# Two HGRN2 products moved from VectorE to GpSimd in a two-block transformer kernel

**Profiler page.** One profiled execution on the slowest core, in us unless ns is written; L12 is line 12 of the kernel. 1 busy time (PEld: TensorE's weight loads), 2 busy tenths in 40 slices (PEclk: granted clock), 3 DMA queues, 4 the chain that ended last, 5 costly groups with the idle time before them and its releaser, 6 DMA issues.

```text
span 3066.7 us, 45780 instructions
## 1 busy us (share of the span) xinstructions
PE 2982.3 (97%) x18258; PEld 2610.0 (85%) x18258; DVE 2356.7 (77%) x2826; ACT 1817.0 (59%) x2208; POOL 126.8 (4%) x71
## 2 busy tenths in 40 slices
PE   8999999999899999999999999999999999999998
PEld 7887788887688899999888999987888888888886
DVE  6667677988766767566767675668999999999998
ACT  4447445443444556564444565638777877877876
POOL 0010000004200101010001010100000000000000
PEclk9999999999999999999999999999999999999999
DMA  5553454553355544435555444458999999999996
GB/s 208 191 206 114 182 180 176 186 186 109 110 186 202 197 153 164 156 138 188 184 192 181 160 154 157 141 201 334 359 362 357 363 353 357 371 357 359 371 354 240
DMA packets 98984, 700.75 MB, mean 228 GB/s; under 512 B 11248, under 2 KB 11760, under 8 KB 15344
## 3 DMA queue, kind: packets, MB, share of 16 engines
q1 hardware_dynamic: 98800, 698.21, 61.9%
HBM read 693.97 MB, written 1.05 MB: 227 GB/s over the span
## 4 chain that ended last, share of the span: by engine, by line
PE 90%; DVE 6%; ACT 2%; issue 1%; DMA 0%; SPq 0%; DVEq 0%; ACTq 0%
PE ps L1087 65%; PE ps L1058 12%; PE ps L1066 6%; DVE weight_low L882 1%; PE ps L3588 1%; DVE work L2220 1%; PE ps L2632 0%; PE ps L3613 0%; PE ps L2653 0%; PE ps L2642 0%; ACT weight_high L834 0%; PE ps L3364 0%; DVE weight_low L2192 0%; PE ps L2593 0%; PE ps L2560 0%
## 5 line engine op out<-in xcount | busy, mean ns | idle before, releaser
L1087 PE MATMUL ps<-weight_high,act_parts 128*128 128x256 f32 (+1 forms) x1984 | 504.0, 341 | 7.4 <-DVE act_parts L2254 2.3
L1087 PE MATMUL ps<-act_parts,weight_high 128*128 128x256 f32 x2624 | 483.0, 286 | 5.7 <-DVE act_parts L503 2.9
L1058 PE MATMUL ps<-act_parts,weight_high 128*128 128x512 f32 x1760 | 461.2, 394 | 9.6 <-DVE act_parts L373 4.8
L2924 DVE TENSOR_TENSOR weight_low<-ring,weight_high 128x2048 fp32r<-128x2048 f32 x122 | 279.6, 2292 | 232.7 <-PE ps L1087 222.4
L1087 PEld LDWEIGHTS ps<-act_parts,weight_high 128*128 128x128 f32 x2624 | 409.4, 192 | 15.0 <-issue 8.0
L1087 PEld LDWEIGHTS ps<-weight_high,act_parts 128*128 128x128 f32 x1984 | 344.9, 191 | 53.5 <-issue 7.7
L1058 PEld LDWEIGHTS ps<-act_parts,weight_high 128*128 128x128 f32 x1760 | 317.7, 189 | 73.1 <-issue 8.6
L1087 PE MATMUL ps<-act_parts,weight_low 128*128 128x256 f32 x1312 | 371.7, 283 | 0.0
L1087 PE MATMUL ps<-weight_low,act_parts 128*128 128x256 f32 (+1 forms) x992 | 335.2, 338 | 0.0
L3486 DVE TENSOR_TENSOR weight_low<-ring,weight_high 128x1024 fp32r<-128x1024 f32 x224 | 272.1, 1225 | 19.9 <-ACT weight_high L3478 9.1
L3486 DVE TENSOR_TENSOR weight_low<-ring_more,weight_high 128x1024 fp32r<-128x1024 f32 x224 | 269.1, 1223 | 20.2 <-ACT weight_high L3478 16.3
(11 more groups left out here) (466 smaller groups left out, 5648.2 us busy)
## 6 DMA issues: line engine op xcount, KB each, us to landing
ring<-in_l_moe_up SPq DMA_DIRECT2D x110, 1024.0 KB, 5.7
ring_more<-in_l_moe_down SPq DMA_DIRECT2D x110, 1024.0 KB, 5.8
ring<-in_l_w_in SPq DMA_DIRECT2D x92, 1024.0 KB, 4.8
vtm<-in_l_moe_gate SPq DMA_DIRECT2D x55, 1024.0 KB, 6.3
merged<-in_l_moe_gate SPq DMA_DIRECT2D x55, 1024.0 KB, 6.3
ring<-in_l_ffn_down SPq DMA_DIRECT2D x52, 1024.0 KB, 4.8
ring<-in_l_ffn_up SPq DMA_DIRECT2D x35, 1024.0 KB, 4.8
ring_more<-in_l_ffn_gate SPq DMA_DIRECT2D x32, 1024.0 KB, 4.8
```

What stands on the lines that cost most here:

```text
L1058: return c.nc.tensor.matmul(c.ps[:, bank, :], still, c.act[:, k, :, :].rearrange("p s t -> p (s t)"), start=k == 0, stop=k == KD - 1, skip ...
L1087: ins = nc.tensor.matmul(out, still[a], moving[b], start=first and n == 0, stop=last and n == 2, skip_group_check=True)
L2924: nc.vector.tensor_tensor(weight_low[u % 2], raws[u % 2], weight_high[u % 3].bitcast(F32), ALU.subtract).then_inc(low.sem, 1)
```

**Old kernel.**

| what | value |
|---|---|
| median of three runs | 3069.58 us (3068.87 to 3069.61) |
| profiled execution, its own time | 3068.87 us |
| profiled execution, span | 3066.7 us |
| TensorE busy | 2982.3 us, 97% |
| VectorE busy | 2356.7 us, 77% |
| ScalarE busy | 1817.0 us, 59% |
| GpSimd busy | 126.8 us, 4% |
| share of the chain that ended last | PE 90%, DVE 6%, ACT 2%, issue 1% |
| L2924 `make_low`, 128x2048 on VectorE, mean | 2292 ns |
| L3022 `E2*K`, 128x1024 on VectorE, median | 1220 ns |
| L2985 `ret_split` on VectorE, 128x512, at 1193.36 us | 0.68 us |
| TensorE busy from 1127 to 1150 us and from 1735 to 1760 us | 23.00 of 23.00 and 25.00 of 25.00 us |

**Computes.**

```python
def hgrn2_scan(q, log_f, k, v):
    # n = S // 32 blocks of L = 32 tokens, H = 8 heads, DK = DV = 128
    bcum = jnp.cumsum(log_f.reshape(B, n, L, H, DK), axis=2)
    q_t = qc * jnp.exp(bcum)
    k_t = kc * jnp.exp(-bcum)
    a = jnp.where(causal, jnp.einsum('bnthd,bnshd->bnhts', q_t, k_t), 0.0)
    o_intra = jnp.einsum('bnhts,bnshv->bnthv', a, vc)
    b_last = bcum[:, :, -1]
    k_state = kc * jnp.exp(b_last[:, :, None] - bcum)
    blk_decay = jnp.exp(b_last)
    def step(state, inp):
        q_n, ks_n, v_n, d_n = inp
        o = jnp.einsum('bthd,bhdv->bthv', q_n, state)
        state = d_n[..., None] * state + jnp.einsum('bshd,bshv->bhdv', ks_n, v_n)
        return state, o
```

**Patch.**

`E2*K` and `O*K` (the keys) run on GpSimd in place of VectorE, in a new function `hg_keys`; `M*q` and `q*z` stay on VectorE, now one behind the other two units before the half starts. The four exponentials signal once, behind the fourth, in place of after the second and the fourth; both VectorE and GpSimd wait for that. In the rotation GpSimd writes its products to two buffers in place of four, so its third and fourth product wait until VectorE has added the first and the second.

```diff
             def hg_score(h):
-                pe.wait_ge(queries.sem, queries.base + 2 * half + 1)
+                pe.wait_ge(queries.sem, queries.base + half + 1)
                 pe.wait_ge(keys.sem, keys.base + half + 1)
...
             def hg_output(h):
-                pe.wait_ge(queries.sem, queries.base + 2 * (h // 4) + 2)
...
             def hg_exps(half):
                 act.wait_ge(bsummed.sem, bsummed.base + half + 1)
                 nc.scalar.activation(E2, M, ACT.Exp, scale=-1.0)
-                nc.scalar.activation(M, M, ACT.Exp).then_inc(exped.sem, 1)
+                nc.scalar.activation(M, M, ACT.Exp)
...
             def rope_add(k):
-                nc.vector.tensor_tensor(seg[:, 2 * k:2 * k + 2, :], prod[k], turns[k], ALU.add)\
+                nc.vector.tensor_tensor(seg[:, 2 * k:2 * k + 2, :], prod[k % 2], turns[k], ALU.add)\
...
             def hg_queries(half):
-                dve.wait_ge(exped.sem, exped.base + 2 * half + 1)
-                nc.vector.tensor_tensor(M, M, q[half], ALU.mult).then_inc(queries.sem, 1)
-                nc.vector.tensor_tensor(E2, E2, K, ALU.mult)
-                dve.wait_ge(exped.sem, exped.base + 2 * half + 2)
-                nc.vector.tensor_tensor(O[half], O[half], K, ALU.mult).then_inc(keys.sem, 1)
-
-            def hg_raise(half):
+                dve.wait_ge(exped.sem, exped.base + half + 1)
+                nc.vector.tensor_tensor(M, M, q[half], ALU.mult)
                 nc.vector.tensor_tensor(q[half], q[half], z[half], ALU.mult).then_inc(queries.sem, 1)
...
                     if u == RECUR[half] - 2:
                         hg_queries(half)
-                    if u == RECUR[half] - 1:
-                        hg_raise(half)
...
         @block.gpsimd
             for k in range(4):
                 wait_taken(pool, k)
-                nc.gpsimd.tensor_tensor(prod[k], seg[:, 2 * k:2 * k + 2, :],
+                if k >= 2:
+                    pool.wait_ge(roped.sem, roped.base + k - 1)
+                nc.gpsimd.tensor_tensor(prod[k % 2], seg[:, 2 * k:2 * k + 2, :],
                                         cos.unsqueeze(1).to_broadcast([P, 2, T]), ALU.mult).then_inc(rscaled.sem, 1)
 
+            def hg_keys(half):
+                pool.wait_ge(exped.sem, exped.base + half + 1)
+                nc.gpsimd.tensor_tensor(E2, E2, K, ALU.mult)
+                nc.gpsimd.tensor_tensor(O[half], O[half], K, ALU.mult).then_inc(keys.sem, 1)
+
+            hg_keys(0)
             for i in range(4):
                 wait_taken(pool, RG + i)
                 pool.wait_ge(scaled.sem, scaled.base + i + 1)
                 o = o_ret[:, 2 * i:2 * i + 2, :]
                 nc.gpsimd.tensor_tensor(o, o, gate[i % 2], ALU.mult).then_inc(gated.sem, 1)
+            hg_keys(1)
```

More of the change, by code:

```diff
@@ L3201, in mixer_stage @@
         s.advance(4)
-    for s in (sigmoid, bounded, logged, bsummed, keys, hg_scaled):
+    for s in (sigmoid, bounded, logged, bsummed, exped, queries, keys, hg_scaled):
         s.advance(2)
-    for s in (exped, queries):
-        s.advance(4)
     hg_rooted.advance(1)
```

**Estimate beforehand.** The prediction took TensorE, busy without a gap in the mixer passes, as the bound. Four stalls of 3.2 us, 12.8 us together, on top of 3069.6 us gave 3082.4 us, range 3076.5 to 3087.

**Effect.** Slower: a run takes 0.57% more time than it did.

The changed kernel takes 3087.09 us (median of five runs, 3086.2 to 3087.7) against 3069.58 us before (3068.3 to 3069.77): 17.5 us more, ratio 1.0057 with a 95% interval of 1.0045 to 1.0069.

The account below looks back on a forecast made before the run.

Parts of the forecast that it names:

- main mechanism: VectorE and GpSimd take turns on SBUF products; after the last exponential, 9.4 us of work in turn delays TensorE's next product.
- No gain from a freed VectorE: In the two mixer passes TensorE is busy without a gap, so taking work off VectorE shortens nothing.
- Four stalls of 3.2 us, 12.8 us: TensorE stands 3.8 us in layer 0's first half, 2.6 in layer 1's last; all four total 12.8 us.
- Nothing behind gives it back: Behind the four stalls TensorE is full too, so none of the 12.8 us is recovered.
- The rotation's buffers cost nothing: In the rotation, product buffers wait for each other, but retention starts about 7 us after the last rotation: no cost.

**Why the mechanism was right and the size too small.**

The prediction was 3082.4 us with a range of 3076.5 to 3087.0; 3087.09 us was measured. The direction and the main mechanism held. The sum was short by 4.7 us and the time lies just above the range, because two terms were put at nothing: the clock behind a stall, and the rotation's buffers.

**The main cause.** VectorE and GpSimd don't overlap on products between tiles in SBUF, the on-chip memory, and the change makes them meet on the chain that releases TensorE. From the last exponential, two VectorE products, two GpSimd products and the low part of the next weight, for which TensorE's next product waits, ran one behind the other in 8.97 us (9.4 forecast), and TensorE, busy without a gap before, stood. With two GpSimd products, for which nobody waits, added in each layer of the kernel before, VectorE's product of 1.22 us took 3.43 us and its 2.29 us subtraction 4.47 us, and the kernel slowed from 3068.8 to 3076.0 us. With the key products back on VectorE and all else of the change kept, the kernel took 3074.0 us in place of 3087.1. The Trainium skill, "SBUF — State Buffer", section on SBUF's two separate sides, calls the port pair that the two engines share "an **exclusive lock**, not a bandwidth split", taken for a whole instruction, also against a VectorE operation with two SBUF inputs: the trace agrees with these numbers. The Trainium skill, "GPSIMD Engine Reference", section "Performance versus the Vector engine", has GpSimd 1.96 times slower on a two-input fp32 operation of 2048 columns; here it is 2.36 against 1.22 us, 1.93 times, at 1024 columns.

**No gain from a freed VectorE.** Right. VectorE's busy time even rose, from 2356.7 to 2364.8 us, as it is held inside its instructions (`make_low`, 2292 ns on average before, took 2362).

**Four stalls of 3.2 us, 12.8 us.** Right in size. The four are one in each head half of the two layers; the product behind each stall started 3.7, 3.6, 3.0 and 2.4 us late, 12.7 us together. The closeness is partly luck. The turns took 0.4 us less than forecast, and the product that waits had started 0.25 us earlier before the change than the prediction read from the chain (1140.31, not 1140.56 us); the two errors nearly cancel.

**Nothing behind gives it back.** True, but taken to mean that nothing behind costs more either, and this step failed. At two of the four places the granted clock fell to 1.2 GHz for a while, and the product behind the stall, 5.84 us before, took 8.10 and 7.19 us: 2.26 and 1.35 us more, 3.6 together. At the other two it took 5.85 and 5.87 us. The forecast had no term for the clock. This is the largest part of what was missing.

**The rotation's buffers cost nothing.** Wrong. The prediction put the retention scores about 7 us after the last rotation. They stand in TensorE's order directly behind the product of the same unit, and before the change the rotation ended at 1070.33 us and the scores began at 1070.88: 0.55 us of room. The held-back GpSimd products delayed VectorE by more than that. In the changed kernel TensorE lost 0.8 and 1.1 us there; with this part alone 0.8 and 0.8.

**The sum.** 12.7 (waits) + 3.6 (clock) + 1.9 (rotations) = 18.2 us by these rounded figures and 18.3 in the trace, where the medians differ by 17.5. The prediction had only the first term.

**What the cause needs.** The move of the keys alone, with the exponentials' two signals kept, took 3071.7 us (3068.8 without it, at the edge of what the timing resolves) and slowed TensorE in the four halves by 1.8 us only, since one GpSimd product fell into time in which VectorE waited for ScalarE anyway. The single signal and the new order, with the keys on VectorE, slowed it by 4.3 us there. Together they cost 16.3 us: each alone uses up room that the other then lacks, and where the clock falls that is added. Whether four rotation buffers in the changed kernel would save the full 1.9 us wasn't tried.

**What to carry to other kernels.**

Before moving a product from VectorE to an idle GpSimd, treat both as one engine for products between SBUF tiles, and add the work from the signal that releases it to the wait of the engine that sets the time: here 8.97 us against 5.35 us of room (1134.96 to 1140.31 in the kernel before). Read that room per place, and for each buffer that is taken away as well, from who comes directly behind in the waiting engine's own order. When a stall hits a TensorE that was full, forecast a second term, for the clock in the product behind it: here it was 0 to 2.3 us a stall.

**What was not expected of the hardware.**

How long TensorE stood didn't decide alone whether its clock fell. In the changed kernel the clock fell around a stall in which TensorE stood for 2.8 of 4.6 us (mean 0.69 in the product behind) and stayed at 1.00 around one of 3.1 of 4.0 us. With the two GpSimd products that nobody waits for it also fell in layer 0 (3.0 us late, 1.4 us more in the product behind) and not in layer 1 (2.2 us late). So a stall of this sort costs between 2.2 and 6 us here, and what decides whether the clock falls stays open.

On the stretches where both had work, GpSimd got its turn after every VectorE instruction even when VectorE had its next one ready, and the other way round, in the changed kernel and with the two added products alike: two GpSimd products cost two VectorE instructions one wait each of about 2.2 us, never both to one.
